# A two-layer decoder trunk on one core: moving tiles in on-chip memory so that large operands share one start offset

## The edit

Three declarations move. `x`, `xth` and `xtl` go behind the small shared tiles instead of standing ahead of them. `cin` goes ahead of the mixer's weight buffers, and a tile of 128 bytes per partition that nothing uses (`filler`) comes behind it. No instruction, shape or semaphore changes.

```diff
@@ shared tiles @@
         eps = sb("eps", [P, 2])
-        x = sb("x", [P, TT, D])
-        xth, xtl = sb("xth", [P, KD, T], F32R), sb("xtl", [P, KD, T], F32R)
         lb, omlb = sb("lb", [P, DEPTH, H]), sb("omlb", [P, DEPTH, H])
...
         iota, fold = sb("iota", [P, P]), sb("fold", [P, SLOTS])
+        x = sb("x", [P, TT, D])
+        xth, xtl = sb("xth", [P, KD, T], F32R), sb("xtl", [P, KD, T], F32R)
@@ the mixer's tiles @@
         small = m("small", [P, 8, 8])
+        cin = m("cin", [P, 4, CONV - 1 + T])
+        m("filler", [P, 32])
         whi_m, wlo_m = m("whi_m", [P, 2, 4, 512], F32R), m("wlo_m", [P, 2, 4, 512], F32R)
         gqkv = m("gqkv", [P, 16, T])
...
         lng1, lnb1 = hg_hf[:, 0].rearrange("p h t -> p (h t)"), hg_hf[:, 1].rearrange("p h t -> p (h t)")
-        cin = m("cin", [P, 4, CONV - 1 + T])
         he = cin[:].rearrange("p c t -> p (c t)")[:, 0:H * T].rearrange("p (h t) -> p h t", h=H)
```

## The computation

```python
for l in range(DEPTH):                                   # DEPTH = 2
    proj = x @ w_in[l]                                   # 1024 -> 12296 columns
    branches = retention, gated delta rule, HGRN2 of parts of proj
    projected = einsum('bsnv,nvd->bsnd', branches, w_branch[l])
    merged = sum(sigmoid(m_g + merge_b) * projected)
    x = layer_norm(ALPHA * x + merged @ w_out[l])
    for e in range(16):                                  # combine is zero but for 2 experts per token
        h = silu(x @ w_gate[l, e]) * (x @ w_up[l, e])
        y = y + combine[:, e:e + 1] * (h @ w_down[l, e])
    x = layer_norm(ALPHA * x + y)
```

## Where the time went without the edit

| quantity | value |
|---|---|
| median of 3 runs | 1745.77 us |
| lowest and highest | 1740.07 and 1747.81 us |
| profiled execution, its own time | 1750.94 us |
| its span | 1749.3 us |
| mean granted TensorE clock, share of full speed | 0.943 |
| TensorE matmuls busy | 1525.0 us (87%) |
| VectorE busy | 1197.3 us (68%) |
| ScalarE busy | 980.5 us (56%) |
| chain that ended last: matmuls, VectorE, ScalarE | 55%, 17%, 11% |

### One profiled run, no edit

One profiled execution on the slowest core, in us unless ns is written; L12 is line 12 of the kernel. 1 busy time (PEld: TensorE's weight loads), 2 busy tenths in 40 slices (PEclk: granted clock), 3 DMA queues, 4 the chain that ended last, 5 costly groups with the idle time before them and its releaser, 6 DMA issues.

```text
span 1749.3 us, 22023 instructions
## 1 busy us (share of the span) xinstructions
PE 1525.0 (87%) x7971; PEld 1283.0 (73%) x7971; DVE 1197.3 (68%) x1219; ACT 980.5 (56%) x848; POOL 36.4 (2%) x51
## 2 busy tenths in 40 slices
PE   3998999899994899988769899998999758889985
PEld 3977888798873777777658688897887657777764
DVE  3658666565557788887655677564656668798885
ACT  2573444533534888776536635435435347778873
POOL 2000000000001000000010000000000000000000
PEclk8999999999996999998979999999999879999998
DMA  7444334444424799999465343444344338899982
GB/s 222 145 145 150 121 124 148 140 135 134 148 110 174 265 350 342 333 339 328 169 207 160 112 153 112 150 134 141 127 145 151 120 144 329 320 331 351 352 332 102
DMA packets 101531, 349.66 MB, mean 200 GB/s; under 512 B 7640, under 2 KB 8288, under 8 KB 76832
## 3 DMA queue, kind: packets, MB, share of 16 engines
q1 hardware_dynamic: 98560, 339.03, 55.7%
q0 software_dynamic: 2848, 9.05, 2.0%
HBM read 347.01 MB, written 1.05 MB: 199 GB/s over the span
## 4 chain that ended last, share of the span: by engine, by line
PE 55%; DVE 17%; issue 12%; ACT 11%; DMA 4%; SPq 0%; PEld 0%; PEldq 0%; DVEq 0%; ACTq 0%
PE pb L484 9%; PE pb L486 9%; PE pb L485 9%; DVE wlo L1729 8%; ACT whi L1146 4%; DMA raw<-in_moe_w_gate 4%; PE pb L493 3%; PE pb L495 2%; PE pb L496 2%; PE pc L827 2%; PE pb L773 2%; PE pc L829 2%; ACT whi_m L910 2%; PE pc L523 2%; DVE wlo_m L1324 1%
## 5 line engine op out<-in xcount | busy, mean ns | idle before, releaser
L1324 DVE TENSOR_TENSOR wlo_m<-raw,whi_m 128x2048 fp32r<-128x2048 f32 x128 | 295.5, 2310 | 335.2 <-ACT whi_m L910 330.6
L910 ACT ACTIVATE whi_m<-raw 128x2048 fp32r<-128x2048 f32 x128 | 244.2, 1911 | 459.6 <-PE pb L486 353.0
L1729 DVE TENSOR_TENSOR wlo<-raw,whi 128x2048 fp32r<-128x2048 f32 x192 | 433.1, 2289 | 98.2 <-ACT whi L1146 98.0
L1146 ACT ACTIVATE whi<-raw 128x2048 fp32r<-128x2048 f32 x192 | 363.1, 1909 | 79.8 <-PE pc L829 42.4
L484 PE MATMUL pb<-whi_m,xth 128*128 128x512 f32 x576 | 235.8, 409 | 8.2 <-DVE wlo_m L1324 8.2
L485 PE MATMUL pb<-wlo_m,xth 128*128 128x512 f32 x576 | 229.0, 398 | 0.0
L486 PE MATMUL pb<-whi_m,xtl 128*128 128x512 f32 x576 | 229.0, 398 | 0.0
L762 PE MATMUL pc<-whi,xg 128*128 128x512 f32 x512 | 203.1, 397 | 22.0 <-DVE wlo L1729 19.6
L763 PE MATMUL pc<-wlo,xg 128*128 128x512 f32 x512 | 199.7, 390 | 0.0
L762 PEld LDWEIGHTS pc<-whi,xg 128*128 128x128 f32 x512 | 96.1, 188 | 54.1 <-DVE wlo L1729 32.1
L484 PEld LDWEIGHTS pb<-whi_m,xth 128*128 128x128 f32 x576 | 109.2, 190 | 34.8 <-DVE wlo_m L1324 9.9
(11 more groups left out here) (362 smaller groups left out, 2353.5 us busy)
## 6 DMA issues: line engine op xcount, KB each, us to landing
raw<-in_w_in SPq DMA_DIRECT2D x96, 1024.0 KB, 5.6
raw<-in_moe_w_gate SPq DMA_DIRECT2D x64, 1024.0 KB, 5.0
raw<-in_moe_w_up SPq DMA_DIRECT2D x64, 1024.0 KB, 6.7
raw<-in_moe_w_down SPq DMA_DIRECT2D x64, 1024.0 KB, 6.7
raw<-in_w_branch SPq DMA_DIRECT2D x24, 1024.0 KB, 5.0
raw<-in_w_out SPq DMA_DIRECT2D x8, 1024.0 KB, 5.0
mbias<-in_merge_b POOLq DMA_DIRECT2D x12, 256.0 KB, 4.0
x<-in_x SPq DMA_DIRECT2D x1, 1024.0 KB, 7.3
```

The source lines that it names most:

```text
L910: A.do(fn(whi_m[:, u % 2], raw[:, u % RAW], ACT.Copy), mix_hi, lay * MIX_UNITS + u + 1)
L1146: A.do(fn(whi[:, c % SPLIT], raw[:, c % RAW], ACT.Copy), split_hi, base + c + 1)
L1324: V.do(tt(wlo_m[:, u % 2], raw[:, u % RAW], whi_m[:, u % 2].bitcast(F32), ALU.subtract), mix_lo, lay * MIX_UNITS + u + 1)
L1729: V.do(tt(wlo[:, c % SPLIT], raw[:, c % RAW], whi[:, c % SPLIT].bitcast(F32), ALU.subtract), split_lo, base + c + 1 + CREDIT)
```

## Expected

The prediction took TensorE to bound the kernel, its matmuls busy for 87% of the span. It summed a gain of 0 to 3 us out of 1745.8 and forecast 1745 us, range 1735 to 1756.

## Measured

The kernel needs nearly the same time, 0.49% less.

| quantity | before | after |
|---|---|---|
| median of 6 runs each | 1746.57 us | 1740.56 us |
| lowest and highest | 1740.07 and 1747.81 us | 1735.64 and 1740.97 us |
| profiled execution, its own time | 1750.94 us | 1735.89 us |
| TensorE matmuls busy | 1525.0 us | 1507.8 us |

The ratio is 0.9951, with an interval of 0.9927 to 0.9975: half a per cent faster, small but clear of the scatter. The two profiled executions differ by 15 us, more than the medians do. About 9 us of that lie in the first layer's expert stage, where TensorE spent 20.5 us at the lower of its two clock levels (1.2 instead of 2.4 GHz) before and 3.4 us after; in a second profile of the same changed kernel it was 14.7 us.

The account below looks back on a forecast made before the run.

Parts of the forecast that it names:

- the weight splits: Mixer, on VectorE and ScalarE: split difference 21 ns times 128, 2.7 us at most, almost none reaching the end.
- the two stages as a comparison: Mixer against expert stage, already at the new offset: low-part matmuls 398 against 390 ns, but 412 in the down projection.
- the collision: Mixer's 1,728 matmuls: xth and weight buffers at one offset collide, 398 to 412 ns, 24 us; chance of slower 0.1.
- The term: Mixer's matmuls with a low part as moving operand: the offset was credited with nothing.

## Review

### Why the prediction was right on the time and wrong on the mixer's matmuls

The prediction gave 1745 us with a range of 1735 to 1756 and 0.8 for a difference within 0.5%. The median came out at 1740.56 us, 6.0 us below the kernel before, with a ratio of 0.9951; in a second set of runs the change took 1739.06 us beside 1749.97, with a ratio of 0.9937. The range held both times; the first ratio lies just within 0.5%, the second beyond it. The prediction's sum was a gain of 0 to 3 us, because it credited the matmuls with nothing. That step, which decided what gain there was, missed, and that the time still lay in the range is luck in part: a range of 21 us had room for no gain as well as for 10 us of it.

**The main cause of the gain** is the pace of the mixer's matmuls with 512 columns: the distance from one start to the next, at the full clock level, fell from about 233.4 to 227.4 ns, because the stationary operand's tile (the split tokens, held still) and the moving operand's (the split weights, streamed past them) now start at the same offset past a multiple of 1024 bytes. There are 576 + 256 of them on each of three lines, so 2,496 x 6 ns = 15 us. The 1,152 matmuls with 256 columns, where the roles are swapped, got slower by 1.5 ns on average, 2 us in all. Of the 13 us of matmul time left, the medians show 6 to 11. A part comes back as waits: behind the 512-column matmuls, the distances of over 0.6 us from one start to the next add up to 33.9 us in each layer's mixer, and to 31.6 before. With the change kept but for the start of the split tokens, which were put off the weights by their old distance, the kernel took 1750.87 us beside 1749.97 before and 1739.06 with the change: pace and time both went back. In the profiles of these two layouts the mixers of both layers, from the first to the last weight matmul, took 986.6 and 976.2 us, so the loss lies in the stage whose matmuls slowed.

**Right: the weight splits.** The prediction said that VectorE's and ScalarE's splits hardly change and are off the path. They went from 2310 to 2303 ns and from 1911 to 1910, and both engines still idle ahead of them, for 331.6 and 451.9 us.

**Right in its method, wrong in its reading: the two stages as a comparison.** The prediction saw that the expert stage already had the layout that the change gives the mixer, and read 398 ns in the mixer against 390 in the experts. Most of those 8 ns were the effect. The prediction set them aside because another expert matmul, the down projection, showed a mean of 412 ns, so that the offset was credited with nothing. That mean mixed clock levels and stalls: 15 of its 256 records began at half the clock, where the median is 628 ns, and the median of all was 389. Among medians there was no scatter left to hide 5 to 7 ns: the 512-column matmuls on expert weights stood at 389, those of the mixer at 394 to 396. The term was sized at zero; by the distances of the starts it was 13 us of TensorE time, of which 6 to 11 us reached the end.

**Wrong way round: the collision.** The strongest way to a slower kernel was that operands at one offset collide and 1,728 matmuls (those on `xth` and `xtl`; 768 more work on `yth` and `ytl`) slow down. It was so only for the 256-column matmuls, whose median went from 281 to 283 ns. For the long ones the common offset is the fast case.

**Which offset.** With every large tile but the landing buffers (`raw`) at 896 instead of 64, the mixer's weight matmuls and the experts' both stayed at 389 ns, and the kernel took 1739.88 us beside 1751.08 before (ratio 0.9918). It is the relation of the two operands, not a favoured address, as far as two common offsets can show. Nor need the operands themselves start equally past a multiple of 1024: the second half of the tokens starts 512 bytes further into each row of its tile than the first, and in the changed kernel the matmuls of either half repeat at a median of 227 ns. The Trainium skill, in "SBUF — State Buffer", section "A bandwidth-pool intuition that's wrong (but worth ruling out)", says that TensorE has a second, independent read port for weight loads. Equal pace at every pair of offsets, as one would draw from that, is not what these traces show: 389 ns at equal starts, 394 ns with the two starts 64 bytes apart.

**Where it pays.** The same loss put on the expert stage alone (stationary operands moved by 64 bytes) slowed its matmuls from 389 to 394 ns, and the kernel kept its gain, at 1735.05 us and a ratio of 0.9934. There TensorE waits for the split weights, and these waits shrank from 20.7 to 14.3 us. So the pace seems to pay only in a stage that TensorE bounds; a loss of a few us in the experts is within the intervals.

**What stays open.** Half of the change gave as much time as all of it: with the mixer's tiles moved alone the ratio was 0.9927 (0.9898 to 0.9956), with the tokens moved alone 0.9928 (0.9891 to 0.9964). In the first of the two the matmuls saved only about 6 us by their starts, and the interval begins at about 8 us. Its profile shows those 6 us (977.9 us for the mixers of both layers, beside 984.1 before), but it was taken of the slowest of ten executions, 1746.06 us. Whether scatter or other waits makes up the rest was not settled. Nor do the runs show by what mechanism the distance of the two starts sets the pace.

### What to carry to other kernels

Where a stage is bound by matmuls, look at the medians of one and the same shape across tiles: a few ns that differ by tile, and not by time, can be the layout. Give the stationary and the moving operand of the long matmuls the same start offset; both common ones that were tried did here, and the matmuls of 256 columns wanted another distance. Compare medians at one clock level, never means over both.

### What the runs showed of the hardware

At the full clock level, a matmul of 128 x 128 by 512 columns on `fp32r` tiles, with its weight load, repeated every 227 ns when both operands' tiles started at the same offset past a multiple of 1024 (64 and 64, or 896 and 896), also where the operands themselves lay 512 bytes further apart. It repeated every 233 ns where the moving tile's start less the stationary's, taken modulo 1024, was 288, 480 or 960 bytes, and every 228 to 230 ns at 832. With 256 columns it repeated at a median of 120 ns for equal starts, 117 to 118 ns at 544 and 736 bytes, and 114 ns at 192. The splits on VectorE showed no such dependence between the two layouts: their medians in the mixer were 2292 ns before, at 896, and 2293 after, at 64.
